# Attention of a streaming encoder block: values and row sums from one full-array matmul, and new places for the normalization by row sums

**Profiler page.** One profiled execution on the slowest core, in us unless ns is written; L12 is line 12 of the kernel. 1 busy time (PEld: TensorE's weight loads), 2 busy tenths in 40 slices (PEclk: granted clock), 3 DMA queues, 4 the chain that ended last, 5 costly groups with the idle time before them and its releaser, 6 DMA issues.

```text
span 3889.0 us, 55795 instructions; the slowest of 8 cores (3853.7 to 3889.0 us)
## 1 busy us (share of the span) xinstructions
PE 3709.8 (95%) x18492; PEld 1535.4 (39%) x18492; DVE 1641.3 (42%) x2312; ACT 1378.3 (35%) x2186; POOL 358.6 (9%) x542
## 2 busy tenths in 40 slices
PE   7998899899999999999999999999999999899998
PEld 3443344344433344433443334433344333332343
DVE  2234634535443354534445253542445423433454
ACT  1013322322223322343324433255332555466410
POOL 1012212001110010000100000000100000100000
PEclk9999999999999999999999999999999999999999
DMA  9899679633995357643445334542345422322354
GB/s 188 178 190 211 170 148 186 196 129 123 210 220 174 120 155 192 176 149 114 155 151 176 104 114 158 163 154 92 110 156 161 152 93 93 109 79 73 106 168 143
DMA packets 165279, 577.51 MB, mean 148 GB/s; under 512 B 18832, under 2 KB 27024, under 8 KB 165008
## 3 DMA queue, kind: packets, MB, share of 16 engines
q1 hardware_dynamic: 132080, 476.43, 37.0%
q0 software_dynamic: 32928, 97.53, 16.5%
HBM read 596.96 MB, written 74.45 MB: 173 GB/s over the span
## 4 chain that ended last, share of the span: by engine, by line
PE 79%; DMA 9%; issue 4%; DVE 3%; ACT 3%; POOL 1%; DVEq 0%; POOLq 0%; ACTq 0%; SPq 0%
PE pbig L607 38%; PE pbig L633 18%; PE pbig L772 5%; DMA ws<-w_tiles 5%; PE pbig L525 4%; PE pbig L507 4%; PE pbig L528 3%; PE pbig L652 3%; DMA wscr<-ws 2%; DMA ws<-wscr 2%; PE pbig L667 1%; ACT xTs L808 1%; PE pbig L739 1%; DMA xTs<-xT 1%; DVE xres L942 1%
## 5 line engine op out<-in xcount | busy, mean ns | idle before, releaser
L607 PE MATMUL pbig<-xTs,ws 128*128 128x512 bf16 x7680 | 1752.9, 382 | 37.5 <-DMA ws<-w_tiles 12.9
L607 PEld LDWEIGHTS pbig<-xTs,ws 128*128 128x128 bf16 x7680 | 719.0, 98 | 1019.0 <-issue 222.4
L808 ACT ACTIVATE xTs<-pbig,biasT 128x512 bf16<-128x512 f32 (+3 forms) x1152 | 686.8, 648 | 595.0 <-PE pbig L507 594.3
L633 PE MATMUL pbig<-ws,hT 128*128 128x512 bf16 x3840 | 874.4, 382 | 23.3 <-DMA ws<-w_tiles 16.9
L1068 DVE SCALAR_TENSOR_TENSOR sg<-sg,pbig 128x512 f32<-128x512 f32 x480 | 329.6, 687 | 935.3 <-ACT sg L866 935.1
L866 ACT ACTIVATE sg<-pbig 128x512 f32<-128x512 f32 x480 | 286.4, 597 | 1060.8 <-PE pbig L607 1060.7
L633 PEld LDWEIGHTS pbig<-ws,hT 128*128 128x128 bf16 x3840 | 361.5, 98 | 505.6 <-issue 100.1
L1073 DVE TENSOR_TENSOR hT<-sg,pbig 128x512 bf16<-128x512 f32 x480 | 329.5, 686 | 334.5 <-PE pbig L607 325.9
L1087 DVE SCALAR_TENSOR_TENSOR xres<-pbig,xres 128x512 f32<-128x512 f32 x240 | 161.9, 681 | 430.8 <-PE pbig L633 430.0
L507 PE MATMUL pbig<-qT,kT 64*128 64x512 bf16 (+3 forms) x1152 | 215.1, 368 | 30.6 <-ACT xTs L808 21.0
L772 PE MATMUL pbig<-xTs,ws 128*128 128x512 bf16 x1024 | 227.6, 379 | 3.7 <-DMA ws<-w_tiles 3.7
(11 more groups left out here) (123 smaller groups left out, 1824.5 us busy)
## 6 DMA issues: line engine op xcount, KB each, us to landing
ws<-wscr SPq DMA_DIRECT2D x686, 512.0 KB, 3.7
ws<-w_tiles POOLq DMA_DIRECT2D x170, 512.0 KB, 11.6
wscr<-ws SPq DMA_DIRECT2D x110, 512.0 KB, 9.3
xres<-x SPq DMA_DIRECT2D x8, 2048.0 KB, 11.2
out<-xres SPq DMA_DIRECT2D x32, 512.0 KB, 7.3
lnp<-ln_g SPq DMA_DIRECT2D x24, 512.0 KB, 5.8
lnp<-ln_b SPq DMA_DIRECT2D x24, 512.0 KB, 7.2
xTs<-xT POOLq DMA_DIRECT2D x16, 512.0 KB, 9.9
```

The source lines that it names most:

```text
L607: ins = pe.matmul(bank(b), lhsT=ws[:, sl, dc * 256 + (fc % 2) * 128:dc * 256 + (fc % 2 + 1) * 128], rhs=xT[:, par, dc, :], start=dc == 0, ...
L633: ins = pe.matmul(bank(b), lhsT=hT[:, fc, tc * 128:(tc + 1) * 128], rhs=ws[:, sl, fcl * 512:(fcl + 1) * 512], start=fc == 0, stop=fc == 15)
L808: act.activation(out=Pt(i)[:, w % 2, e, c0:T], in_=bank(4 + e)[:, c0:T], func=AF.Exp, scale=0.125, bias=biasT[:, j, 2 * c + e:2 * c + e + ...
```

**Timings so far.**

| | before |
|---|---|
| time, median of 3 runs | 3939.76 us (3885.39 to 4042.92) |
| time of the profiled execution | 3890.73 us |
| its span, slowest core | 3889.0 us (cores 3853.7 to 3889.0) |
| granted TensorE clock, by core | 0.985 to 0.989 |
| TensorE busy | 3709.8 us (95%) |
| VectorE busy | 1641.3 us (42%) |
| ScalarE busy | 1378.3 us (35%) |
| GpSimd busy | 358.6 us (9%) |
| chain that ended last, by engine | TensorE 79%, DMA 9%, ScalarE 3%, VectorE 3% |

**Reference program.**

```python
def forgetting_attention(q, k, v, fg_logit):        # 8 heads of 64
    cum = jnp.cumsum(jax.nn.log_sigmoid(fg_logit), axis=1)
    ...
        s = jnp.einsum('bhqd,bhkd->bhqk', qh[:, :, q0:q1], kh[:, :, :q1]) * scale
        s = s + cum[:, :, q0:q1, None] - cum[:, :, None, :q1]
        s = jnp.where(mask, s, -1e30)
        p = jax.nn.softmax(s, axis=-1).astype(vh.dtype)
        outs.append(jnp.einsum('bhqk,bhkd->bqhd', p, vh[:, :, :q1]))
...
# one layer, width 1024, FFN width 4096
x = layer_norm(a * x + 0.5 * swiglu(x, ffn1...))
z = x @ w_in                                        # q, k, v, lx, lg, forget gates
fox = forgetting_attention(q, k, v, fg)             # 512 wide
lru = jax.nn.gelu(lg) * rg_lru(conv(lx))            # 512 wide
x = layer_norm(a * x + concat([fox, lru]) @ w_out)
x = layer_norm(a * x + 0.5 * swiglu(x, ffn2...))
```

**Modification.** One block of 128 keys in `Vf` now has 528 columns: for each head pair 64 values, two columns of ones, 64 values, two more columns (the ones are written by GpSimd after the projection of the values). A window of 128 columns at offset 0 holds the first head's values and a column of ones at row 64; the window at offset 2 holds the second head's values in rows 64 to 127 and a column of ones at row 63. So one matmul with 128 columns of weights gives values and row sums of a head, one bank for each head. At a pair end ScalarE copies the two value halves, VectorE copies the 32-partition groups with the sums, GpSimd starts two transfers that spread each row of sums over 64 partitions, and the reciprocals and the product follow `RECIP` ticks later (12, in tile 0 one). The last units of a tile come 8 to 11 ticks earlier.

```diff
--- before.py
+++ after.py
@@ -29,7 +29,8 @@
 NTICK = 192
 PRE = 16
 POST = 176
-VW = NCH * 512 + 64
+VB = 528
+VW = NCH * VB
 
 
 def build_program():
@@ -82,6 +83,7 @@
     identb = sb("identb", [128, 128], BF16)
     tri = sb("tri", [128, 128])
     ones = sb("ones", [128, 128])
+    sums = sb("sums", [128, T])
     e127 = sb("e127", [128, 128])
     wabd = sb("wabd", [128, 4, 128], BF16)
     wxbd = sb("wxbd", [128, 4, 128], BF16)
@@ -117,7 +119,12 @@
         return xb[:, o % 2, :]
 
     def vblk(j):
-        return Vf[:, j * 512:(j + 1) * 512]
+
+        return Vf[:, j * VB:(j + 1) * VB].rearrange("p (h n) -> p h n", h=8)[:, :, 0:64]
+
+    def vwin(j, c, e):
+
+        return Vf[:, j * VB + 132 * c + 2 * e:j * VB + 132 * c + 2 * e + 128]
 
 
     def Pt(i):
@@ -189,6 +196,8 @@
     s_pv = sem("s_pv")
     s_ova = sem("s_ova")
     s_ovd = sem("s_ovd")
+    s_one = sem("s_one")
+    s_rs = sem("s_rs")
     s_ri = sem("s_ri")
     s_fox = sem("s_fox")
     s_hal = sem("s_hal")
@@ -421,9 +430,12 @@
     NU = [4 * n for n in NJ]
     U0 = [sum(NU[:i]) for i in range(NT)]
     A_START = [PRE + 2 if i == 0 else 2 for i in range(NT)]
-    A_END = [90 if i == 0 else 184 if i < 7 else POST - 5 for i in range(NT)]
+    A_END = [81 if i == 0 else 176 if i < 7 else POST - 16 for i in range(NT)]
     UT = [[A_START[i] + u * (A_END[i] - A_START[i]) // NU[i] for u in range(NU[i])] for i in range(NT)]
     FLUSH = [UT[i][-1] + 1 for i in range(NT)]
+
+
+    RECIP = [12 if UT[i][NJ[i]] - UT[i][0] > 16 else 1 for i in range(NT)]
 
     def units_at(i, t):
         return [u for u in range(NU[i]) if UT[i][u] == t]
@@ -513,20 +525,17 @@
             if u == 0:
                 wait_wfree(pe, i, 6)
                 wait_wfree(pe, i, 7)
-                pe.wait_ge(s_const, 1)
+                pe.wait_ge(s_one, i + 1)
             elif j == 0:
-                pe.wait_ge(s_ova, 4 * i + c)
-                pe.wait_ge(s_ovd, 4 * i + c)
+                pe.wait_ge(s_ova, 2 * (4 * i + c))
+                pe.wait_ge(s_ovd, 2 * (4 * i + c))
             pe.wait_ge(s_p, 2 * w + 2)
             if j >= 4 * i:
                 pe.wait_ge(s_msk, 16 * i + 4 * c + (j - 4 * i) + 1)
             c0 = max(j - 4 * i, 0) * 128
             for e in range(2):
-                pe.matmul(bank(6)[64 * e:64 * e + 64, c0:T], lhsT=vblk(j)[:, (2 * c + e) * 64:(2 * c + e + 1) * 64],
-                          rhs=Pt(i)[:, w % 2, e, c0:T], start=j == 0, stop=j == NJ[i] - 1)
-            for e in range(2):
-                ins = pe.matmul(bank(7)[64 * e:64 * e + 64, c0:T], lhsT=Vf[:, VW - 64:VW],
-                                rhs=Pt(i)[:, w % 2, e, c0:T], start=j == 0, stop=j == NJ[i] - 1)
+                ins = pe.matmul(bank(6 + e)[:, c0:T], lhsT=vwin(j, c, e), rhs=Pt(i)[:, w % 2, e, c0:T],
+                                start=j == 0, stop=j == NJ[i] - 1)
             ins.then_inc(s_pv, 1)
 
         def lru_gates(i, c, t):
@@ -692,8 +701,8 @@
                                 pe.wait_ge(s_lru, 4 * i + 4)
                                 pe.wait_ge(s_p, 2 * (U0[i] + NU[i]))
                             elif dh == 0 and tc == 2:
-                                pe.wait_ge(s_ova, 4 * i + 4)
-                                pe.wait_ge(s_ovd, 4 * i + 4)
+                                pe.wait_ge(s_ova, 2 * (4 * i + 4))
+                                pe.wait_ge(s_ovd, 2 * (4 * i + 4))
                             elif dh == 1:
                                 f = ford(0, i + 1) if i < 7 else ford(1, 6)
                                 pe.wait_ge(s_y, YB[f, 1] + (4 if i < 7 else 0) + tc + 1)
@@ -811,7 +820,9 @@
         def out_copy(i, c):
             act.wait_ge(s_pv, U0[i] + (c + 1) * NJ[i])
             act.wait_ge(s_fox, 4 * i + c)
-            act.copy(out=Ov[:], in_=bank(6)).then_inc(s_ova, 1)
+            for e in range(2):
+                p = slice(64 * e, 64 * e + 64)
+                act.copy(out=Ov[p, :], in_=bank(6 + e)[p, :]).then_inc(s_ova, 1)
 
         def lru_acts(i, c):
             g = 4 * i + c
@@ -888,7 +899,7 @@
                     evac_t(2, pt - 1, idx, b)
                 elif kind == "v":
                     act.wait_ge(s_pj, 22 * pt + idx + 1)
-                    act.copy(out=vblk(4 * pt + idx), in_=bank(b)).then_inc(s_ve, 1)
+                    act.copy(out=vblk(4 * pt + idx), in_=bank(b).rearrange("p (h n) -> p h n", h=8)).then_inc(s_ve, 1)
                 elif kind == "fg":
                     act.wait_ge(s_fga, pt + 1)
                     act.activation(out=fge[:], in_=fgz[:], func=AF.Exp, scale=-1.0).then_inc(s_fge, 1)
@@ -959,15 +970,16 @@
             dve.wait_ge(s_fox, 4 * i + c)
             if i not in (0, 7):
                 dve.wait_ge(s_sc, 4 * i + 4)
-            dve.tensor_copy(out=rs[:], in_=bank(7)).then_inc(s_ovd, 1)
+            dve.tensor_copy(out=sums[64:96, :], in_=bank(6)[64:96, :]).then_inc(s_ovd, 1)
+            dve.tensor_copy(out=sums[32:64, :], in_=bank(7)[32:64, :]).then_inc(s_ovd, 1)
 
         def inverse(i, c, hf):
-            dve.wait_ge(s_ovd, 4 * i + c + 1)
+            dve.wait_ge(s_rs, 32 * (4 * i + c + 1))
             dve.reciprocal(out=rs[:, hf * 256:(hf + 1) * 256], in_=rs[:, hf * 256:(hf + 1) * 256]).then_inc(s_ri, 1)
 
         def finish(i, c):
             dve.wait_ge(s_ri, 2 * (4 * i + c) + 2)
-            dve.wait_ge(s_ova, 4 * i + c + 1)
+            dve.wait_ge(s_ova, 2 * (4 * i + c + 1))
             dve.tensor_tensor(out=foxT(i, c), in0=Ov[:], in1=rs[:], op=ALU.mult).then_inc(s_fox, 1)
 
         def conv(i, c, k):
@@ -1044,9 +1056,9 @@
                     o = t - pair_end(i, c)
                     if o == 0:
                         row_sums(i, c)
-                    elif o == 1 or o == 2:
-                        inverse(i, c, o - 1)
-                    elif o == 3:
+                    elif o == RECIP[i] or o == RECIP[i] + 1:
+                        inverse(i, c, o - RECIP[i])
+                    elif o == RECIP[i] + 2:
                         finish(i, c)
 
         def ffn(k, i, ph, pi, lo=0, hi=NTICK):
@@ -1245,6 +1257,17 @@
                 pool.affine_select(out=blk, in_=blk, pattern=[[0, 2], [1, 128]], compare_op=ALU.is_ge, fill=0.0,
                                    base=0, channel_multiplier=-1).then_inc(s_msk, 1)
 
+        def spread_sums(i, c):
+            g = 4 * i + c
+            pool.wait_ge(s_ovd, 2 * g + 2)
+            pool.wait_ge(s_fox, g)
+            pool.dma_start(out=rs[0:64, :], in_=sums[64:65, :].unsqueeze(1).to_broadcast([1, 64, T])).then_inc(s_rs, 16)
+            pool.dma_start(out=rs[64:128, :], in_=sums[63:64, :].unsqueeze(1).to_broadcast([1, 64, T])).then_inc(s_rs, 16)
+
+        def v_ones(i):
+            pool.wait_ge(s_ve, 4 * i + 4)
+            pool.memset(Vf[:, 4 * i * VB:(4 * i + 4) * VB].rearrange("p (c n) -> p c n", c=16)[:, :, 64:66], 1.0).then_inc(s_one, 1)
+
         def halo_in(i, c):
             g = 4 * i + c
             pool.wait_ge(s_wd, 16 * i + c + 1)
@@ -1283,6 +1306,9 @@
             if ph == "A":
                 for u in units_at(i, t):
                     mask(i, u)
+                for c in range(4):
+                    if t == pair_end(i, c):
+                        spread_sums(i, c)
             if ph == "F" and i <= 5 and t == 162:
                 pool.wait_ge(s_u, 32 * (ford(1, i) + 1))
                 load_xt(i + 2)
@@ -1315,7 +1341,6 @@
         pool.memset(tri[:], 1.0)
         pool.memset(ones[:], 1.0)
         pool.memset(e127[:], 1.0)
-        pool.memset(Vf[:, VW - 64:VW], 1.0)
         pool.memset(expo[:, 0:1], -0.5)
         pool.memset(wtmp, 0.0).then_inc(s_c0, 1)
         pool.wait_ge(s_c0, 1)
@@ -1336,6 +1361,7 @@
         load(BASE["in", 0] + 1)
         for e in range(8):
             load(BASE["in", 0] + 2 + e)
+        v_ones(0)
         for i in range(NT):
             if i < 7:
                 ffn(0, i + 1, "A", i, PRE if i == 0 else 0)
@@ -1352,6 +1378,7 @@
                 to_bf16(2, i)
                 for e in range(6):
                     load(m + 4 + e)
+                v_ones(i + 1)
                 if i < 6:
                     ffn(1, i, "F", i)
             else:
```

**Effect.** Slower: a run takes 0.84% more time than it did.

The changed kernel is slower by 0.8%: the ratio to the kernel before is 1.0084, with a 95% interval of 1.0046 to 1.0123. Its four executions took 3912.10, 3924.68, 4182.57 and 4370.02 us (median 4053.62) against 3912.57 us median before. In the two long ones the four cores of one die, or all eight, ran at a lower granted clock, which happens to either kernel, so the ratio is taken without such executions: 3912 to 3925 us stand against about 3885 us.

A forecast was written before the change was run, and what follows sets the result against it. TensorE, busy 95% of the span, was taken to set the pace. A gross gain of about 57 us, less 12, about 5 and about 10 us, left about 30 us off the profiled 3889 us: 3858 us, range 3815 to 3925 us.

The forecast's parts named there:

- That TensorE sets the pace and that the saving is small, not the 211.5 us of the row-sum line: Attention units: TensorE is busy 95% of the span; four paired matmuls (0.56 us) become two (0.46 us), saving about 0.10 us.
- The gross gain of 57 us, less 12 us where ScalarE's exponentials bound tiles 6 and 7: About 0.10 us for each of 576 units; in tile 7 and part of 6, shorter units become longer waits, losing 12 us.
- VectorE stalls four times, and the FFN with it for part of that: about 10 us: Tile 0: the reciprocal comes one tick after the row sums, so waiting for the spreading transfers costs about 10 us.
- That the transfers are late because weight loads share their queue: Tile 0: the spreading transfers share a queue with weight loads that land in 7.9 us there.
- About 5 us for the second copies at the pair ends: At 32 pair ends, two half copies follow each other on ScalarE and VectorE where there was one: about 5 us lost.
- The strongest way to the other side, 3940 us: Spreading transfers land 10 us or more late at many pair ends, holding VectorE 32 times 3 us beyond the slack: 3940 us.

**Why the prediction was wrong.**

The main cause of the measured outcome is the wait for the spread row sums in tile 0. VectorE takes the reciprocal there one tick after the row sums, the later of the two transfers that spread them lands 10 to 13 us after them, and VectorE's part of the FFN stands behind it in program order. Four such waits sum to 41.6 us on core 0; the tile's attention stretch grew from 97.5 to 140.8 us, more than the 29.7 us that tiles 1 to 6 won. With the reciprocal moved to ten ticks and nothing else altered, the stretch fell to 105.7 us and the kernel from 1.0084 to 0.9955 of the time before. The forecast was a gain of about 30 us; the median core lost 18.7 us. The 49 us between the two are about 31 us in tile 0 (41.3 us more than with the new matmuls alone, against 10 forecast), 8 us in tile 7 and 10 us in tiles 1 to 6.

- **That TensorE sets the pace and that the saving is small, not the 211.5 us of the row-sum line: right.** The forecast was 0.10 us for a unit of 512 columns, because the four half-width matmuls already ran in pairs side by side. It measured 0.12 us (0.56 to 0.44). The Trainium skill ("TensorEngine Tiling (Array Packing)", section "Overview") gives column tiling a speedup of up to two where 64 columns of weights suffice, and its section "Tiling Modes" says that a change of the tiling mode drains the engine. The trace before agrees with the first: two such matmuls took 0.24 us; what the full array saves here goes with having fewer changes of mode, but no run separates that part.
- **The gross gain of 57 us, less 12 us where ScalarE's exponentials bound tiles 6 and 7: right.** With the new matmuls and copies in the old timing TensorE's busy time fell by 64 us (3697.1 to 3633.0 us on core 1), and the idle time of tiles 6 and 7 rose by 13.6 us. The stretches of tiles 1 to 7 became shorter by 43.8 us, against the forecast 45 us. Units with four FFN matmuls kept their 1.89 us, units with eight went from 2.71 to 2.59 us.
- **"VectorE stalls four times, and the FFN with it for part of that: about 10 us": this is the step that failed.** The place and the number of the stalls were right, the size was 41.3 us beyond the same matmuls without the transfers, 43.3 us beyond the kernel before. The FFN has only a few ticks of room: TensorE did 12 more matmuls and then stood for 8.18 us. In addition the transfers started 4 us late in one of the four cases, behind a mask on GpSimd, and each stop brought a stretch of half clock (1.2 GHz), some 48 us of tile 0 in all, which the forecast had left out.
- **That the transfers are late because weight loads share their queue: wrong.** The first transfer of a pair landed after 6.1 to 6.8 us at all 32 pair ends of core 0, in tile 0 (6.2) as in tile 7 (6.2), where no weights pass through that queue. The second, issued 0.5 us later, took 7.2 to 9.8 us in every tile. It is the plain duration of these transfers. The Trainium skill ("DMA: Bandwidth & Descriptors", section "Anatomy of one DMA — SWDGE (gpsimd) path") has a fit of about 2.0 us plus bytes at 436 GB/s, an estimate of 2.3 us for 128 KB; the 6.2 us measured decide.
- **About 5 us for the second copies at the pair ends: of the right order at most, as no run measures it alone.** Forecast without the stalls in tile 0 was a gain of 40 us, and with the new matmuls and copies in the old timing the eight stretches became shorter by 41.8 us.
- **The strongest way to the other side, 3940 us, with transfers that land late at all 32 pair ends and 3 us of waiting at each: nearer in size than the forecast, wrong in its places.** VectorE waited 86.9 us in all on core 0, but in 11 places: four in tile 0, and the last pair of tiles 1 to 7. At the other 21 pair ends the 12 ticks hid the 8.5 to 11.1 us from the row sums to the landing.
- **Left out: the earlier placing of the units.** Put alone into the kernel before, it made tile 7 longer by 8.0 us, which fits that the 4.0 us won there by the matmuls became 3.9 us lost. In tiles 1 to 6 the changed kernel gave 10.1 us less than the matmuls alone; how much of that is the placing is open.
- **Left out: the last pair of every tile.** VectorE has little to do in the 12 ticks behind it, so it comes to the reciprocal early and waited another 2.9 to 8.3 us there in tiles 1 to 7 (45 us on core 0). Little of it shows in the time: from the output projection of a tile to the next tile's first QK matmul the changed kernel takes 7.5 us more than before behind tiles 2 to 6 together, and 5.4 us less behind tiles 0 and 1.

**What to carry to other kernels.**

Price a new transfer inside an in-order engine by its full time to landing, and set it against the room of what stands behind that wait, not against the mean idle time of the engine: here VectorE was 42% busy and its stop of 13 us still stopped TensorE. Where a helper's delay is hidden by a distance in the schedule, look at the stage that is too short for that distance; the seven tiles that kept it waited for no transfer in their first three pairs, the one that didn't cost more than the others won. And a gain in matmul work is worth something only in the units that TensorE bounds, which the period of one unit (1.89 us unchanged, 2.71 to 2.59) shows before any sum over lines does.

**What the runs showed of the hardware.**

- A 128 KB transfer from one row of SBUF into 64 partitions, issued by GpSimd, took 6.1 to 6.8 us to land on core 0, in every stage of the kernel; the second of a pair, issued 0.5 us later, took 7.2 to 9.8 us.
- Two full-array bf16 matmuls of 512 columns (0.44 us) are faster than four of half width in two tiled pairs (0.56 us) although in both cases 2 x 512 columns pass, as the pairs run side by side.
- With the four stops of tile 0 the granted clock fell to 0.50 for some 48 us and cost 6.6 us in slower matmuls, against 37.0 us of idle time: the stop was the larger part by far.
